# A hybrid attention layer on eight cores: first modulation chunk as column products, a late tanh, two single value products

## The chip, the cores and the metric

One Trainium2 chip, all 8 of its cores, one launch. Each core computes the output of its own 64 of the 512 tokens and reads all weights from memory itself; no data passes between cores. The metric is the device time of the slowest core in microseconds (us), as the median of several executions. Engines: TensorE (PE), VectorE (DVE), ScalarE (ACT), GpSimd (POOL), and SyncE (SP), whose queue issues the large transfers.

## The reference

```
shift, scale, gate = split(silu(c) @ w_ada + b_ada, 3)          # D_MODEL = 1024, one row c
h    = rms_norm(x, g_pre) * (1 + scale) + shift                  # x: 512 x 1024
proj = h @ w_in
fq, fk, fv, ff, fz, nq, kc, vc, ks, vs, kw, vw, ng, nz = split(proj)
y_fox = fox_attention(heads(fq), heads(fk), heads(fv), cumsum(log_sigmoid(ff + b_forget))) * silu(fz)
gates = sigmoid(ng)                                              # three weights for each of 8 heads
y_nsa = (gates[0]*compressed + gates[1]*selected + gates[2]*window attention of rope(nq)) * silu(nz)
return x + gate * rms_norm(concat(y_fox, y_nsa) @ w_out, g_post)
```

Everything is float32. There are 8 forgetting heads and 8 sparse heads of 64; with 512 tokens, selected and window attention both see every earlier token.

## The kernel before

**Staging.** The program is written by hand for each engine, with semaphores; every engine works through its own list in order. SP fills 11 slots of `raw` (up to 512 KB each) in the order of the list `UNITS`; a slot is refilled once its last reader has signalled (`released`). The list begins `ada 0, ada 1, w6 0, ada 2, ada 3, w6 1, ...`: for each of 8 chunks c of 128 model columns two halves of the modulation weights and one piece of `w_in`. Then come `wq`, `w2nd`, `w1k`, `w1v`, `fv`, `gate`, `wz`, `wo`. Accurate float32 products are made from a high and a low part: ACT rounds (`high(n)`, L387, makes `w_hi`), POOL subtracts (`low(n)`, L343, makes `w_lo`), and PE does three products (L881 to L883). `high` and `low` take the 24 pieces in one order; `n` = 8 to 11 are the first four pieces of `w2nd`.

**The head.** PE sums the squares of x; DVE and POOL turn them into reciprocal roots (`root_done` counts two pairs of token blocks), and PE spreads them over the partitions (`spread_roots`, L896). For each chunk c, `ada_half(c, 0)` and `ada_half(c, 1)` (L905) multiply silu(c), broadcast to 32 columns as the stationary operand, with 256 moving weight columns, four products a half. The result lies in rows; so `ada_copy` (DVE, L569) copies it out of PSUM, `columns` (PE, L924) transposes it, and `modulation` (DVE, L586 to L590) reduces it to a shift and a scale for each partition. With these ACT makes `h_hi` (L393) and DVE `h32` and `h_lo` (L596, L599). The chunk's products follow on PE (L984, L988, L993 for chunks 0 and 1, `mm3` from chunk 2 on), with the modulation products of a later chunk between them. In front of the first chunk, and in its gaps, `keep_awake` (L931) issues products whose results nobody reads.

**The middle.** After chunk 7 PE makes this core's queries and the three gate values of each head (`own_tokens` L1024 and `gate_columns` L1018, bank 7), then the `w2nd` pieces (`value_tiles`, `fox_key_tiles`), with q transposes after piece 1 and `hidden(0)` (L1073) after piece 2. `hidden(0)` waits for the four blocks that POOL adds up after `low(11)` (`block_inputs`, L283), and for DVE's `q_low` (`q_cut`). In ACT's list stand, in this order: the quarter swaps of two key tiles (L407), the tanh of the gates (L420, waits for the last gate product), `high(8)` to `high(11)`, `q_bd` (L455, waits for the last query product), `high(12)`, `nk_high`, `q_high`. In DVE's list `rope_sum(T_KC)` (L634) is followed by the gates' half-and-half step (L656) and by the rotation of the queries (L659 to L664).

**The attention.** Twelve steps s: 8 sparse (N_NSA = 8; two steps share one group of score products `native_scores`, L1182), then 4 forgetting pairs. PE's list at step s: for even s from 2 on `native_scores(s)`; `transposes(s-1)` (L1208); for s < 8 the forget-head value product `fox_values(s)`; then the products of probabilities and values, `values` (L1227 for sparse steps, 32 recorded instructions for two steps):

```
                if s > N_NSA:
                    values(s - 1)
                elif s and s % 2 == 0:
                    values(s - 2)
                    values(s - 1)
```

`native_scores(2)` waits for DVE's maximum of step 1 (L828), `values(s)` for ACT's copy of the transposed probabilities (L495).

Of the kernel before, what the change touches and what calls it, by code (L numbers as in the profile page):

```python
# [19 lines left out]
ALU = mybir.AluOpType  # L20
ACT = mybir.ActivationFunctionType
# [3 lines left out]
P = 128  # L25
SEQ = 512
DM = 1024
HD = 64
OWN = SEQ // NCORES
NT = SEQ // P  # L30
KD = DM // P
# [24 lines left out]
V_C, V_GPRE, V_BSHIFT, V_BSCALE, V_PEK, V_PEV, V_END = 0, 8, 16, 24, 32, 64, 96  # L56
# [35 lines left out]
N_NSA = 2 * NPAIR  # L92
# [7 lines left out]
def core_program(nc, d):  # L100

    with ExitStack() as ctx:
# [6 lines left out]
        bank = [ctx.enter_context(nc.psum_tensor(f"bank{i}", [P, 512], F32)) for i in range(8)]  # L109
        ADA_BANK, MISC_BANK, RSTD_BANK, AWAKE_BANK = bank[6], bank[7], bank[5], bank[4]  # L110
        OWN_SUM, OWN_RSTD = MISC_BANK[0:OWN, 2 * P:2 * P + 1], MISC_BANK[:, 2 * P + OWN:2 * P + 2 * OWN]
        Q_BANK, NG_BANK, Z_BANK = bank[6], bank[7], bank[2]
# [24 lines left out]
        vecT = sb("vecT", [P, V_END])  # L137
# [6 lines left out]
        silc = sb("silc", [P, 2, KD])  # L144
        bscale1 = sb("bscale1", [P, KD])
        shift = sb("shift", [P, KD])
        amul = sb("amul", [P, KD])
        gates = sb("gates", [P, 12])
# [52 lines left out]
        with ExitStack() as ffs:  # L201
# [15 lines left out]
        ada_ready, ada_copied, col_ready, mod_done, xn_done = (sem(n) for n in (  # L217
            "ada_ready", "ada_copied", "col_ready", "mod_done", "xn_done"))
# [6 lines left out]
        q_used, ng_ready, ng_tanh, gates_done = (sem(n) for n in ("q_used", "ng_ready", "ng_tanh", "gates_done"))  # L225
# [145 lines left out]
        def _(act):  # L371
# [10 lines left out]
            def high(n):  # L382
                u = SPLIT[n]
                w = WIDTH[u[0]]
                act.wait_ge(raw_landed[UNIT[u] % NRAW], landed(u))
                wait_split_slot(act, n)
                act.activation(w_hi[:, n % NSPLIT, 0:w], raw[:, UNIT[u] % NRAW, 0:w], ACT.Copy).then_inc(hi_done, 1)  # L387
# [27 lines left out]
                    act.wait_ge(split_used, KD)  # L415
                act.activation(fk_hi[:, j, :], bank[T_FK0 + j][:, :], ACT.Copy).then_inc(acc_copied, 1)
            swap_quarters(T_KS)
            act.wait_ge(ng_ready, 1)
            for h in range(2):
                act.activation(gates[HD * h:HD * h + HD, :].rearrange("p (j g b) -> p g j b", j=2, g=2),  # L420
                               NG_BANK[0:OWN, 0:24].rearrange("p (g j a b) -> p a g j b", g=2, j=2, a=2)[:, h], ACT.Tanh,
                               scale=0.5).then_inc(ng_tanh, 1)
            high(8)
            high(9)
            high(10)
# [27 lines left out]
            for h in range(2):  # L453
                r = slice(HD * h, HD * h + HD)
                act.activation(q_bd[r, 0:NPAIR, HD * h:HD * h + HD],  # L455
                               Q_BANK[r, 0:256].rearrange("p (j e) -> p j e", j=NPAIR), ACT.Copy, scale=QSCALE)\
                   .then_inc(qfox_done, 1)
            high(12)
            nk_high(0)
            nk_high(1)  # L460
# [23 lines left out]
            for i in range(NPAIR):  # L484
                r = slice(NC * i, NC * i + NC)
                g = i % 2
# [57 lines left out]
        def _(dve):  # L544
# [21 lines left out]
            def ada_copy(c):  # L566

                dve.wait_ge(ada_ready, c + 1)
                dve.tensor_copy(ada_sb[:, :], ADA_BANK[:, 0:2 * P]).then_inc(ada_copied, 1)  # L569
# [3 lines left out]
            for m in range(NT):  # L573
                dve.tensor_tensor_reduce(out=sq_even[:, 0, 32 * m:32 * m + 32], in0=bank[0][:, 32 * m:32 * m + 32], in1=ident32[:, :],
                                         scale=1.0 / DM, scalar=EPS, op0=ALU.mult, op1=ALU.add,
# [5 lines left out]
                dve.tensor_tensor(xT[:, c, :], xT[:, c, :], rstd[:, :], ALU.mult).then_inc(xn_done, 1)  # L581

            def modulation(c):
                dve.wait_ge(col_ready, c + 1)

                link(dve.tensor_reduce(ada_col[:, :], MISC_BANK[:, 0:2 * P].rearrange("p (i j r) -> p i j r", i=2, j=4)[:, :, :, 0],  # L586
                                       AX_X, ALU.add))
                dve.tensor_scalar(shift[:, c:c + 1], ada_col[:, 0:1], vecT[:, V_BSHIFT + c:V_BSHIFT + c + 1], None,
                                  ALU.add).then_inc(mod_done, 1)
                dve.tensor_scalar(amul[:, c:c + 1], ada_col[:, 1:2], bscale1[:, c:c + 1],  # L590
                                  vecT[:, V_GPRE + c:V_GPRE + c + 1], ALU.add, ALU.mult).then_inc(mod_done, 1)
# [7 lines left out]
                dve.tensor_tensor(h_lo[:, c, :], h32[:, :], h_hi[:, c, :].bitcast(F32), ALU.subtract).then_inc(h_cut, 1)  # L599


            ada_copy(0)
            dve.wait_ge(rstd_ready, 1)
            dve.tensor_tensor(xT[:, 0, :], xT[:, 0, :], RSTD_BANK[:, :], ALU.mult).then_inc(xn_done, 1)
            for c in range(KD):
# [41 lines left out]
            for j in range(2):  # L647
# [4 lines left out]
            dve.wait_ge(acc_ready, T_VC + 1)  # L652
            block_inputs(dve, 1, bv_done)
            rope_sum(T_KC)
            dve.wait_ge(ng_tanh, 2)
            dve.tensor_scalar(gates[:, :], gates[:, :], 1.0, 0.5, ALU.add, ALU.mult).then_inc(gates_done, 1)  # L656
            dve.wait_ge(qfox_done, 2)
            q3 = Q_BANK[:, 256:512].rearrange("p (j e) -> p j e", j=NPAIR)
            dve.tensor_tensor(qa[:, :, :], q3, csq[:, 0, :].unsqueeze(1).to_broadcast([P, NPAIR, HD]), ALU.mult)  # L659
# [2 lines left out]
            link(dve.tensor_tensor(qb[:, :, 32:64], q3[:, :, 0:32],  # L662
                                   csq[:, 1, 32:64].unsqueeze(1).to_broadcast([P, NPAIR, 32]), ALU.mult))
            dve.tensor_tensor(q_n[:, :, :], qa[:, :, :], qb[:, :, :], ALU.add).then_inc(qnsa_done, 1)  # L664

            def q_low(half):
                dve.wait_ge(q_hi_done, half + 1)
# [148 lines left out]
            for s in range(NI):  # L816
                i, b = INST[s]
# [46 lines left out]
            for half in range(2):  # L864
                c = slice(256 * half, 256 * half + 256)
# [12 lines left out]
        def _(pe):  # L878
# [6 lines left out]
            def wait_raw(u):  # L885
                pe.wait_ge(raw_landed[UNIT[u] % NRAW], landed(u))
                return raw[:, UNIT[u] % NRAW, :]
# [12 lines left out]
            def ada_half(c, half):  # L900

                w = wait_raw(("ada", 2 * c + half))
                for j in range(4):
                    k = 4 * half + j
                    last = pe.matmul(ADA_BANK[32 * j:32 * j + 32, 0:2 * P], silc[:, 0, k:k + 1].to_broadcast([P, 32]),  # L905
                                     w[:, 256 * j:256 * j + 256], start=(half == 0), stop=(half == 1))
                return last

            def ada(c):

                pe.wait_ge(ada_copied, c)
                ada_half(c, 0)
                ada_half(c, 1).then_inc(ada_ready, 1)

            def columns(c):

                pe.wait_ge(ada_copied, c + 1)
                if c:
                    pe.wait_ge(mod_done, 2 * c)

                if c == 7:
                    pe.wait_ge(var_done, NT + 1)
                for i in range(2):
                    last = pe.transpose(MISC_BANK[:, i * P:i * P + P], ada_sb[:, i * P:i * P + P], ident)  # L924
                last.then_inc(col_ready, 1)

            def keep_awake(n):

                pe.wait_ge(fills_done, 3)
                for _ in range(n):  # L930
                    pe.matmul(AWAKE_BANK[:, 0:P], q_bd[:, 0, :], q_bd[:, 0, :], start=True, stop=True)  # L931
# [23 lines left out]
            for j in range(KD // 2):  # L955
# [3 lines left out]
                last = square_sums(sq_odd[:, j % 2, :], False, j == KD // 2 - 1)  # L959
# [4 lines left out]
                    last.then_inc(var_ready, 1)  # L964
            pe.wait_ge(ident_in, 16)
            pe.wait_ge(silc_done, 1)
            ada_half(0, 0)
            keep_awake(2)
            pe.wait_ge(root_done, 1)
            spread_roots(range(2))  # L970
            ada_half(0, 1).then_inc(ada_ready, 1)
            pe.wait_ge(root_done, 2)
            spread_roots(range(2, NT)).then_inc(rstd_ready, 1)
            columns(0)
            keep_awake(4)


            for c in range(2):
# [7 lines left out]
                s = wait_split(("w6", c))  # L986
# [5 lines left out]
                for i in range(6):  # L992
                    last = pe.matmul(bank[i][:, :], w_hi[:, s, i * P:i * P + P], h_lo[:, c, :], start=False, stop=False)  # L993
                last.then_inc(split_used, 1)
            ada(3)
            for c in range(2, KD):
                s = wait_split(("w6", c))
                pe.wait_ge(h_cut, c + 1)
                for i in range(6):
                    w = slice(i * P, i * P + P)  # L1000
# [33 lines left out]
            pe.wait_ge(own_done, 1)  # L1034
            pe.wait_ge(mod_done, 2 * KD)
            pe.wait_ge(ng_in, 16)
            pe.wait_ge(ada_copied, KD)
            for k in range(KD):
                last = gate_columns(k)
                if k == KD - 1:  # L1040
# [88 lines left out]
            for k in range(KD):  # L1129
                s = wait_split(("w2nd", k))  # L1130
# [181 lines left out]
            for s in range(NI):  # L1312
                if s >= N_NSA:
                    scores(s)
                elif s and s % 2 == 0:
                    native_scores(s)
                if s >= 1:
                    transposes(s - 1)
                if s == 0:
                    forget_transposes()  # L1320
                if s < N_NSA:
                    fox_values(s)
                if s == N_NSA:
                    compressed_products()
                    z_part(0)
                if s == N_NSA + 1:
                    z_part(2, 3)
                if s == N_NSA + 2:
                    native_transposes()
                    z_part(5, 6)  # L1330
                if s == N_NSA + 3:
                    gate_sum()
                if s == 1:
                    pe.wait_ge(c_prob, 1)
                    pe.wait_ge(pt_copied, 1)
                    pe.transpose(PT_BANK[:, 0:P], pc[:, :, :].rearrange("p i n -> p (i n)"), ident).then_inc(pcT_ready, 1)

                if s > N_NSA:
                    values(s - 1)
                elif s and s % 2 == 0:  # L1340
                    values(s - 2)
                    values(s - 1)
                if s == N_NSA:
                    z_part(1)
                if s == N_NSA + 1:
                    z_part(4)
                if s == N_NSA + 2:
                    z_part(7)
# [127 lines left out]
```

## Time and profile before

| | |
|---|---|
| median of 3 executions | 174.56 us (174.32 to 175.22) |
| the profiled execution | 174.08 us, span of its slowest core 172.2 us (core 0; the others 170.8 to 171.9) |
| busy, core 0 | PE 158.5 us (92%), PE weight loads 113.6, DVE 92.0, ACT 65.5, POOL 49.3 |
| moved | 39.83 MB, mean 231 GB/s |
| granted TensorE clock, mean | 0.992 on core 0, 0.986 to 0.999 over the cores |

The span runs from the first to the last instruction of a core; the 1.9 us between 172.2 and 174.08 lie around it. PE is the engine that has most to do, so what counts is the time in which it has nothing to do, and what ended each such gap. Times of day below are in us from the start of the core's span.

### The profile page before, as it was taken

To read this page: it belongs to the slowest core of one execution; us is meant where nothing else is said; L and a number is where in the kernel's file an instruction comes from. 1 tells how busy PE (TensorE), PEld (TensorE's weight loads), DVE (VectorE), ACT (ScalarE), POOL (GpSimd) and SP (SyncE) were. 2 spreads that over 40 slices of the span, in tenths; PEclk is the share of its full clock that TensorE was granted. 3 is DMA by queue.
4 is the path that set the end of the run, shared out by engine and by line. 5 is a ranking of instruction groups with operands and counts; after the bars stand their busy time and mean duration, and the time that the engine had idled before them with its cause. 6 is when DMAs were issued, how large, how long until landed. Compare 5 with 4: busy or idle time off the path is not lost.

```text
span 172.2 us, 3143 instructions; the slowest of 8 cores (170.8 to 172.2 us)
## 1 busy us (share of the span) xinstructions
PE 158.5 (92%) x1217; PEld 113.6 (66%) x1217; DVE 92.0 (53%) x188; ACT 65.5 (38%) x129; POOL 49.3 (29%) x44
## 2 busy tenths in 40 slices
PE   6777799999899999969999999989999999999990
PEld 6553666666576784358789888668787876546650
DVE  0332954756554569948891026896792467115412
ACT  3140431333322158154222154459737252235020
POOL 3003444432242303299983050323242000000001
PEclk9999999999999999999999999999999999999996
DMA  4999999999999995999657385033843899995001
GB/s 75 249 300 301 357 330 330 310 292 301 283 356 334 346 329 195 252 253 317 241 157 192 92 293 187 0 124 122 300 143 111 241 263 314 346 330 219 0 4 63
DMA packets 15135, 39.83 MB, mean 231 GB/s; under 512 B 3088, under 2 KB 3600, under 8 KB 15120
## 3 DMA queue, kind: packets, MB, share of 16 engines
q1 hardware_dynamic: 14832, 39.51, 72.8%
q8 instruction: 10, 0.16, 0.4%
q10 hardware_dynamic: 288, 0.11, 0.4%
q14 instruction: 5, 0.04, 0.1%
HBM read 39.35 MB, written 0.26 MB: 230 GB/s over the span
## 4 chain that ended last, share of the span: by engine, by line
PE 42%; issue 24%; DMA 13%; POOL 7%; SPq 6%; DVE 3%; ACT 2%; POOLq 0%; DVEq 0%; ACTq 0%
DMA raw<-in_ada 13%; PE bank L881 8%; PE bank L883 8%; PE bank L882 8%; PE bank L1024 4%; POOL B L283 4%; POOL w_lo L343 3%; SPq L299 3%; PE bank L905 3%; PE bank L1073 2%; PE bank L984 2%; SPq L293 2%; PE bank L1182 2%; PE bank L1208 1%; PE bank L1227 1%
## 5 line engine op out<-in xcount | busy, mean ns | idle before, releaser
L343 POOL TENSOR_TENSOR w_lo<-raw,w_hi 128x768 fp32r<-128x768 f32 (+2 forms) x24 | 36.7, 1536 | 55.9 <-ACT w_hi L387 55.8
L881 PE MATMUL bank<-w_hi,h_hi 128*128 128x264 f32 (+1 forms) x64 | 23.0, 359 | 1.6 <-POOL w_lo L343 1.6
L387 ACT ACTIVATE w_hi<-raw 128x768 fp32r<-128x768 f32 (+2 forms) x24 | 16.5, 698 | 18.9 <-DMA raw<-in_w 16.0
L881 PE MATMUL bank<-h_hi,w_hi 128*128 128x512 f32 x52 | 21.7, 417 | 0.0
L882 PE MATMUL bank<-w_lo,h_hi 128*128 128x264 f32 (+1 forms) x64 | 21.6, 338 | 0.0
L883 PE MATMUL bank<-w_hi,h_lo 128*128 128x264 f32 (+1 forms) x64 | 21.6, 337 | 0.0
L883 PE MATMUL bank<-h_hi,w_lo 128*128 128x512 f32 x52 | 20.5, 394 | 0.0
L882 PE MATMUL bank<-h_lo,w_hi 128*128 128x512 f32 x52 | 20.4, 392 | 0.0
L1024 PE MATMUL bank<-raw,h_own 128*64 128x512 f32 x64 | 16.1, 608 | 0.0
L881 PEld LDWEIGHTS bank<-w_hi,h_hi 128*128 128x128 f32 x64 | 12.1, 189 | 4.3 <-POOL w_lo L343 2.5
L495 ACT ACTIVATE pT<-bank 128x512 f32<-128x512 f32 x12 | 7.2, 598 | 18.4 <-PE bank L1208 18.3
L883 PEld LDWEIGHTS bank<-w_hi,h_lo 128*128 128x128 f32 x64 | 12.0, 188 | 1.3
L882 PEld LDWEIGHTS bank<-w_lo,h_hi 128*128 128x128 f32 x64 | 12.1, 189 | 1.0
L393 ACT ACTIVATE h_hi<-xT,shift,amul 128x512 fp32r<-128x512 f32 x8 | 6.5, 818 | 15.6 <-DVE amul L590 15.6
L881 PEld LDWEIGHTS bank<-h_hi,w_hi 128*128 128x128 f32 x52 | 9.8, 188 | 3.5 <-issue 2.1
L883 PEld LDWEIGHTS bank<-h_hi,w_lo 128*128 128x128 f32 x52 | 9.8, 188 | 2.2
L367 POOL TENSOR_TENSOR rstd_o<-ssq,mhalf 128x1 f32<-128x1 f32 x1 | 0.6, 552 | 36.6 <-DVE ssq L869 36.6
L882 PEld LDWEIGHTS bank<-h_lo,w_hi 128*128 128x128 f32 x52 | 9.8, 189 | 1.4
L905 PE MATMUL bank<-raw,silc 128*32 128x256 f32 x128 | 9.0, 386 | 1.3 <-DMA raw<-in_ada 1.3
L931 PE MATMUL bank<-q_bd 128*128 128x128 f32 x48 | 8.7, 342 | 1.6 <-POOL q_bd L329 1.6
L770 DVE SCALAR_TENSOR_TENSOR gacc<-raw,silc,gacc 128x1024 f32<-128x1024 f32 x7 | 10.1, 1449 | 0.1
L931 PEld LDWEIGHTS bank<-q_bd 128*128 128x128 f32 x48 | 7.7, 246 | 2.6 <-POOL q_bd L329 1.6
(204 smaller groups left out, 259.7 us busy)
## 6 DMA issues: line engine op xcount, KB each, us to landing
raw<-in_ada SPq DMA_DIRECT2D x16, 512.0 KB, 13.9
raw<-in_wq SPq DMA_DIRECT2D x8, 512.0 KB, 14.6
raw<-in_gate SPq DMA_DIRECT2D x8, 512.0 KB, 3.8
raw<-in_wz SPq DMA_DIRECT2D x8, 512.0 KB, 7.5
raw<-in_wo SPq DMA_DIRECT2D x8, 512.0 KB, 9.7
raw<-in_w SPq DMA_DIRECT2D x8, 384.0 KB, 13.1
raw<-in_w2nd SPq DMA_DIRECT2D x8, 260.0 KB, 9.0
raw<-in_fv SPq DMA_DIRECT2D x8, 256.0 KB, 5.0
```

What stands on the lines that cost most here:

```text
L283: eng.tensor_tensor(B[HD * par:HD * par + HD, which, :, g, :], src, pe, ALU.add).then_inc(done, 1)
L343: pool.tensor_tensor(w_lo[:, s, 0:w], raw[:, UNIT[u] % NRAW, 0:w], w_hi[:, s, 0:w].bitcast(F32), ALU.subtract).then_inc(split_done, 1)
L387: act.activation(w_hi[:, n % NSPLIT, 0:w], raw[:, UNIT[u] % NRAW, 0:w], ACT.Copy).then_inc(hi_done, 1)
L393: act.activation(h_hi[:, c, :], xT[:, c, :], ACT.Identity, bias=shift[:, c:c + 1], scale=amul[:, c:c + 1])\
L495: act.activation(pT[:, s % 2, :], PT_BANK[:, :], ACT.Copy).then_inc(pt_copied, 1)
L770: dve.scalar_tensor_tensor(gacc[:, :], src, silc[:, 0, k:k + 1], gacc[:, :], ALU.mult, ALU.add)\
L881: pe.matmul(dst, l_hi, r_hi, start=start, stop=False)
L882: pe.matmul(dst, l_hi, r_lo, start=False, stop=False)
L883: return pe.matmul(dst, l_lo, r_hi, start=False, stop=stop)
L905: last = pe.matmul(ADA_BANK[32 * j:32 * j + 32, 0:2 * P], silc[:, 0, k:k + 1].to_broadcast([P, 32]), w[:, 256 * j:256 * j + 256], start=(h ...
L931: pe.matmul(AWAKE_BANK[:, 0:P], q_bd[:, 0, :], q_bd[:, 0, :], start=True, stop=True)
L1024: last = pe.matmul(dst[HD * h:HD * h + HD, :], h_own[:, k, :], w[:, 512 * h:512 * h + 512], start=(k == 0), stop=(k == KD - 1))
```

## The change

Five edits, of which the first three are in the head. (1) The shift and the scale of chunk 0 are made as columns by `first_columns`: the weights are stationary (128 x 128), silu(c) is the single moving column, 8 products a half (16 recorded instructions, as float32 takes two each), straight into column 0 of banks 6 and 7. The copy, the transposes and the reduction go for chunk 0; DVE adds the biases straight from PSUM, and semaphore counts shift by one. (2) Both `spread_roots` stand in front of half b of chunk 0. (3) The two `keep_awake` products between half a and the first spread go (four recorded instructions); the four behind stay. (4) ACT's tanh of the gates moves from in front of `high(8)` to behind `q_bd`, and DVE's half-and-half step behind the rotation of the queries. (5) `values(0)` is issued in step 1 and `values(1)` alone in step 2; before, both were issued in step 2.

```diff
@@ ACT
             swap_quarters(T_KS)
-            act.wait_ge(ng_ready, 1)
-            for h in range(2):
-                act.activation(gates[...], NG_BANK[...], ACT.Tanh, scale=0.5).then_inc(ng_tanh, 1)
             high(8)
...
                    .then_inc(qfox_done, 1)
+            act.wait_ge(ng_ready, 1)
+            for h in range(2):
+                act.activation(gates[...], NG_BANK[...], ACT.Tanh, scale=0.5).then_inc(ng_tanh, 1)
             high(12)
@@ DVE
             def modulation(c):
-                dve.wait_ge(col_ready, c + 1)
+                if c == 0:
+                    dve.wait_ge(ada_ready, 1)
+                    dve.tensor_scalar(shift[:, 0:1], bank[6][:, 0:1], vecT[:, V_BSHIFT:V_BSHIFT + 1], None, ALU.add).then_inc(mod_done, 1)
+                    dve.tensor_scalar(amul[:, 0:1], bank[7][:, 0:1], bscale1[:, 0:1], vecT[:, V_GPRE:V_GPRE + 1],
+                                      ALU.add, ALU.mult).then_inc(mod_done, 1)
+                    return
+                dve.wait_ge(col_ready, c)
...
-            ada_copy(0)
             dve.wait_ge(rstd_ready, 1)
...
             rope_sum(T_KC)
-            dve.wait_ge(ng_tanh, 2)
-            dve.tensor_scalar(gates[:, :], gates[:, :], 1.0, 0.5, ALU.add, ALU.mult).then_inc(gates_done, 1)
             dve.wait_ge(qfox_done, 2)
...
             dve.tensor_tensor(q_n[:, :, :], qa[:, :, :], qb[:, :, :], ALU.add).then_inc(qnsa_done, 1)
+            dve.wait_ge(ng_tanh, 2)
+            dve.tensor_scalar(gates[:, :], gates[:, :], 1.0, 0.5, ALU.add, ALU.mult).then_inc(gates_done, 1)
@@ PE
+            def first_columns(half):
+                w = wait_raw(("ada", half))
+                for i in range(2):
+                    for j in range(4):
+                        k = 4 * half + j
+                        last = pe.matmul(bank[6 + i][:, 0:1], w[:, 256 * j + P * i:256 * j + P * i + P], silc[:, 0, k:k + 1],
+                                         start=(k == 0), stop=(k == KD - 1))
+                return last
...
-            ada_half(0, 0)
-            keep_awake(2)
+            first_columns(0)
             pe.wait_ge(root_done, 1)
             spread_roots(range(2))
-            ada_half(0, 1).then_inc(ada_ready, 1)
             pe.wait_ge(root_done, 2)
             spread_roots(range(2, NT)).then_inc(rstd_ready, 1)
-            columns(0)
+            first_columns(1).then_inc(ada_ready, 1)
             keep_awake(4)
...
-                if s > N_NSA:
+                if s in (1, 2) or s > N_NSA:
                     values(s - 1)
                 elif s and s % 2 == 0:
```

## Rows read from the trace of the kernel before

**Rows 1.** Timeline, PE, core 0: start, us; in brackets idle before, releaser.
```profile
47.36 0.64 PE L905 MATMUL bank<-raw,silc 128*32 128x256 f32 x8 [0.46 <-DMA raw<-in_ada]
...
74.78 0.39 PE L881 MATMUL bank<-w_hi,h_hi 128*128 128x264 f32 x1 [1.59 <-POOL w_lo L343]
85.24 1.97 PE L1073 MATMUL bank<-raw,B 128*62 128x128 f32 x32 [0.42 <-POOL B L283]
...
113.99 0.50 PE L1182 MATMUL bank<-nk_hi,q_hi 64*128 64x512 f32 x2 [0.51 <-DVE negm L828]
```

**Rows 2.** Chain that ended last, 35 to 48 us: start, us, what.
```profile
35.89 11.43 DMA raw<-in_ada
```

**Rows 3.** Timeline, PE, the head of core 0.
```profile
14.23 0.64 PE L905 MATMUL bank<-raw,silc 128*32 128x256 f32 x8 [0.25 <-DMA raw<-in_ada]
...
16.61 0.64 PE L905 MATMUL bank<-raw,silc 128*32 128x256 f32 x8 [0.63 <-DMA raw<-in_ada]
17.18 0.71 PE L896 MATMUL bank<-kon,rstd_col 128*128 128x128 f32 x4
...
20.18 0.47 PE L984 MATMUL bank<-h_hi,w_hi 128*128 128x512 f32 x1 [0.98 <-ACT h_hi L393]
```

**Rows 4.** Timeline of the head of core 0, ACT and DVE.
```profile
17.85 0.84 ACT L387 ACTIVATE w_hi<-raw 128x768 fp32r<-128x768 f32 x1 [5.69 <-DMA raw<-in_w]
...
18.86 0.27 DVE L590 TENSOR_SCALAR amul<-ada_col,bscale,vecT 128x1 f32<-128x1 f32 x1
```

**Rows 5.** Timeline, PE weight loads, near the end of core 0.
```profile
167.08 0.30 PEld L1366 LDWEIGHTS bank<-ssq,kon 128*128 128x128 f32 x2 [0.39 <-ACT o_sb L539]
```

**Rows 6.** Timeline, PE, core 5.
```profile
14.94 0.64 PE L905 MATMUL bank<-raw,silc 128*32 128x256 f32 x8 [0.53 <-DMA raw<-in_ada]
...
20.16 0.47 PE L984 MATMUL bank<-h_hi,w_hi 128*128 128x512 f32 x1 [0.98 <-ACT h_hi L393]
...
46.22 1.07 PE L905 MATMUL bank<-raw,silc 128*32 128x256 f32 x16
```

**Rows 7.** Spans of the cores: the span, mean granted clock.
```profile
core 5: 171.5 us, clock 0.999
```

**Rows 8.** Timeline, ACT, core 0, 65 to 76 us.
```profile
65.90 2.43 ACT L407 ACTIVATE t_swap<-bank 32x512 f32<-32x512 f32 x4
72.33 0.38 ACT L420 ACTIVATE gates<-bank 64x12 f32<-64x12 f32 x2 [4.00 <-PE bank L1018]
72.73 2.21 ACT L387 ACTIVATE w_hi<-raw 128x520 fp32r<-128x520 f32 x4
74.85 0.77 ACT L455 ACTIVATE q_bd<-bank 64x256 f32<-64x256 f32 x2
```

**Rows 9.** DMA issues begun from 53.6 to 53.7 us: size, us to landing.
```profile
raw<-in_w2nd SPq DMA_DIRECT2D x1, 260.0 KB, 13.9
```

**Rows 10.** Timeline, POOL, core 0, 68 to 86 us.
```profile
68.47 1.27 POOL L349 TENSOR_TENSOR t_swap<-t_swap,cs 128x512 f32<-128x512 f32 x1 [2.66 <-ACT t_swap L407]
73.44 5.28 POOL L343 TENSOR_TENSOR w_lo<-raw,w_hi 128x520 fp32r<-128x520 f32 x4 [3.70 <-ACT w_hi L387]
78.68 6.51 POOL L283 TENSOR_TENSOR B<-k,vecT 64x496 f32<-64x496 f32 x4
```

**Rows 11.** Timeline, DVE, core 0, 72 to 111 us.
```profile
72.02 0.69 DVE L634 TENSOR_TENSOR k<-k,t_swap 128x512 f32<-128x512 f32 x1
...
77.46 1.80 DVE L634 TENSOR_TENSOR k<-k,t_swap 128x512 f32<-128x512 f32 x1
...
82.29 1.02 DVE L670 SCALAR_TENSOR_TENSOR q_lo<-bank,q_hi 128x512 fp32r<-128x512 f32 x2 [1.32 <-ACT q_hi L431]
...
110.66 1.18 DVE L739 TENSOR_SCALAR pcs<-pcs 128x4 f32<-128x4 f32 x1
```

**Rows 12.** Timeline, PE, core 0, the first value products.
```profile
118.21 1.15 PE L1227 MATMUL bank<-vnf,pT 128*64 128x64 f32 x32
```

**Rows 13.** Busy us by engine in one stage; last: granted clock, DMA share, GB/s.
```profile
14.00:20.20 6.20, 4.37 (x39) 3.06 (x39) 3.15 (x14) 1.82 (x3) 2.80 (x3) 1.00 1.01 318
```

More of the change, by code:

```diff
@@ L417, in _ @@
             swap_quarters(T_KS)
-            act.wait_ge(ng_ready, 1)
-            for h in range(2):
-                act.activation(gates[HD * h:HD * h + HD, :].rearrange("p (j g b) -> p g j b", j=2, g=2),
-                               NG_BANK[0:OWN, 0:24].rearrange("p (g j a b) -> p a g j b", g=2, j=2, a=2)[:, h], ACT.Tanh,
-                               scale=0.5).then_inc(ng_tanh, 1)
             high(8)
@@ L457, in _ @@
                    .then_inc(qfox_done, 1)
+            act.wait_ge(ng_ready, 1)
+            for h in range(2):
+                act.activation(gates[HD * h:HD * h + HD, :].rearrange("p (j g b) -> p g j b", j=2, g=2),
+                               NG_BANK[0:OWN, 0:24].rearrange("p (g j a b) -> p a g j b", g=2, j=2, a=2)[:, h], ACT.Tanh,
+                               scale=0.5).then_inc(ng_tanh, 1)
             high(12)
@@ L907, in ada_half @@
                 return last
+            def first_columns(half):
[6 more added lines that the diff above has]
+                return last
             def ada(c):
-                pe.wait_ge(ada_copied, c)
+                if c == 1:
+                    pe.wait_ge(mod_done, 2)
+                else:
+                    pe.wait_ge(ada_copied, c - 1)
                 ada_half(c, 0)
@@ L915, in columns @@
             def columns(c):
-                pe.wait_ge(ada_copied, c + 1)
-                if c:
-                    pe.wait_ge(mod_done, 2 * c)
+                pe.wait_ge(ada_copied, c)
+                pe.wait_ge(mod_done, 2 * c)
                 if c == 7:
@@ L1036, in _ @@
             pe.wait_ge(ng_in, 16)
-            pe.wait_ge(ada_copied, KD)
+            pe.wait_ge(ada_copied, KD - 1)
             for k in range(KD):
```

## The prediction, made before the change was run

> **What bounds the kernel now.** I read the table of busy times first: PE works for 158.5 of 172.2 us. So the question for each edit is whether it shortens PE's list or closes a gap in it. I then read the timeline of PE for every gap behind the head [rows 1]. There are four that this change can touch: 0.46 us at 47.36, waiting for half b of the modulation weights of chunk 6 to land; 1.59 us at 74.78, waiting for the low part of the first `w2nd` piece; 0.42 us at 85.24, waiting for POOL's blocks; 0.51 us at 113.99, waiting for DVE's maximum. Third, the chain of waits, to see what stands behind the first gap: the transfer was issued at 35.89 and took 11.43 us to land [rows 2]. It sat in a queue that never ran dry; in the head the DMA share is 1.01 [rows 13]. Its landing time, 47.3, is set by the bytes in front of it, not by PE. Last, the timelines of PE, ACT, DVE and POOL in the head [rows 3, 4] and from 65 to 86 us [rows 8, 10, 11], and core 5, whose PE shows no gap in front of its products at 46.22 [rows 6].
>
> **The head: what the first column costs.** Before, half a of chunk 0 takes 0.64 us, half b as much [rows 3], and behind b come a copy, two transposes and a reduction, until DVE ends the scale at 18.86 + 0.27 = 19.13 [rows 4]. PE starts the first real product at 20.18, after ACT's `h_hi`. After, each half is 16 recorded instructions with a 128-column stationary operand and one moving column. The nearest row is the sum near the end of the kernel, of the same form: two loads of 128 columns in 0.30 us, each 0.19 long, so one starts every 0.11 us [rows 5]. That makes 16 x 0.11 = 1.76 us a half where 0.64 stood. The copy, transposes and reduction that go are worth about the same. On core 0: half a 14.23 to 15.99; both spreads, eight instructions, some 0.9 us by the 0.71 of four, of which 0.27 is the tail of the last [rows 3], to 16.9 (half b has landed by 16.61); half b to 16.9 + 15 x 0.11 + 0.27 = 18.8; DVE's two steps, 0.5 with their waits, 19.3. That is 0.2 us later than 19.13. On core 5 the spread and half b were not waited for in this way: half a began at 14.94 and the first product at 20.16 [rows 6]. There: 14.94 + 1.76 = 16.7, spreads 17.6, half b 19.5, DVE 20.0. Before, core 5's scale was ready at about 19.1, if it lay 1.05 ahead of the first product as on core 0: 0.9 us later. The bounds: a load might cost no more than in the value products, 32 loads of 64 columns in 1.15 us [rows 12], so 0.07 for 128 columns. Then core 0 would have its scale at 18.5, and `h_hi` could still not begin before ACT has made `w_hi`, 17.85 + 0.84 = 18.69 [rows 4], so 0.5 us earlier at best; core 5 would win 0.3. From the other side 0.13 us a load adds 0.3 a half: 0.8 later on core 0, 1.5 on core 5. I take 0.11, the row of the same form.
>
> What is that worth at the end? On core 0, nothing either way, up to a loss of 0.46: everything PE does from 20 to 47 us moves with the head, and then it waits for a transfer that lands at 47.3 whatever PE did [rows 1, 2]. An earlier head turns the gap of 0.46 into 0.96, a head later by 0.2 into 0.26. On core 5, with no gap there, the full 0.9 us are lost. It has 171.5 us now [rows 7], 0.7 less than core 0, so it comes to be the slowest by 0.2. The later release of the two first slots moves no landing, for 11 transfers are queued. The spread in front of b hides x's first normalisation, which is off the path. The two fillers that go cost nothing in time; what they held up is a rival.
>
> **The tanh.** ACT has its quarters swapped at 65.90 + 2.43 = 68.33. Then it waits 4.00 us for the last gate product, does the tanh at 72.33, and only at 72.73 copies four `w2nd` pieces in 2.21 us [rows 8]. The first of them landed at 53.6 + 13.9 = 67.5 [rows 9]. With the tanh out of the way ACT copies them from 68.4 to 70.6. POOL is free at 68.47 + 1.27 = 69.74 and takes 5.28 / 4 = 1.32 for a piece [rows 10]: the first low part is there at 71.1, the fourth at 75.0. PE arrives at 74.78 - 1.59 = 73.19 and goes straight on. **Gain 1.59 us.** Behind the four, POOL's blocks (6.51 us [rows 10]) then end at 81.5. PE arrives at `hidden(0)` at 85.24 - 0.42 - 1.59 = 83.23, so this gap goes too. **Gain 0.42 us.** Should piece 11 have landed late, the bound is its old copy, done by 74.94: low part 76.3, blocks 82.8, still ahead of 83.23.
>
> What is late next? `hidden(0)` also waits for DVE's `q_low`, whose end was 82.29 + 1.02 = 83.31. ACT's `q_bd` ended at 75.62; now ACT is idle when the last query product ends at 73.2, so it ends at 74.1 [rows 8]. DVE took 83.31 - 75.62 = 7.69 us from there; now it ends at 81.8 plus the gates' step that is put between. POOL works beside it: the same addition takes 0.69 us at 72.02, where POOL is idle, and 1.80 at 77.46 beside POOL [rows 11]. So the addition at 72.02 becomes 1.80 as well, to 73.8, in the shade of `q_bd`. And the gates' step, next to nothing alone, may cost up to the 1.18 of a step on four columns beside POOL [rows 11]: `q_low` ends between 82.0 and 83.0. That is 0.2 to 1.2 us ahead of PE, so I count nothing, but the margin is thin. The Trainium skill has a rule for just this (GPSIMD Engine Reference, Specifications): GpSimd shares its SBUF interface with VectorE and collides with VectorE instructions that have two SBUF inputs or run in a two-port mode. The two durations of the addition agree with it. By it the gates' step, a one-input instruction in SBUF, collides too, which is the 83.0 end of my bound; the sum stays the same by the rule and by the row.
>
> ACT's tanh itself (0.38 us [rows 8]) now stands between `q_bd` and `high(12)`, which waits for its own landing anyway. The gates are read only in the attention.
>
> **Two single value products.** PE arrives at `native_scores(2)` at 113.99 - 0.51 = 113.48 and waits for a maximum. The 16 instructions of `values(0)` are half of 1.15 us [rows 12], 0.57. Put there they fill the gap and overshoot it by 0.06; in step 2 the same 0.57 are gone. Its operands are there: the copy of the probabilities is two steps of ACT back. **Gain 0.51 us.** The bounds are 0.4 (a second start of such a group costs some 0.1) and 0.57.
>
> **The sum.** On core 0: 172.2 - 1.59 - 0.42 - 0.51 = 169.7. On core 5: 171.5 + 0.9 - 2.5 = 169.9. The slowest goes from 172.2 to 169.9, 2.3 us less; the profiled execution from 174.08 to 171.8; and as it lies 0.5 below the median shown, the median from 174.56 to **172.3 us**. From there to the end PE is dense, and every transfer and copy is released by steps that move along.
>
> **The rivals.** (B) The column products are cheap. Core 5 wins 0.3 instead of losing 0.9, core 0 stays the slowest, 172.0. For it: the value products load 64 columns in 0.036 us [rows 12]. Against it: the row of the same form, 0.11 [rows 5]. The Trainium skill (TensorE: Matmul & The Clock Gate, Back-to-back issue gap) puts products of up to 64 moving columns at a floor of about 25 ns; by it alone a half would be an estimated 16 x 25 = 400 ns, and no run here shows that for 128-column weights. (C) DVE becomes the wait at `hidden(0)`: the gates' step and the additions collide with POOL for longer, or POOL's blocks, now beside other DVE work, do. Each microsecond behind 83.23 is lost; with 0.5 us the time is 172.8, with the whole 0.42 + 1.59 it is 174.3. Against it stand the margins of 0.2 and 1.7 us. (D) The maximum is not the only wait at `native_scores(2)`, or the extra group costs what it fills: 172.8. (E) The tanh's move does nothing, as the copies wait for their transfers instead: 174.3. The landing at 67.5 speaks against it [rows 9]. (F) The other side, slower: the clock. In the head PE is busy 4.37 of 6.20 us, at a granted clock of 1.00, which is the 2.4 GHz level [rows 13]. Fillers go and half the rest becomes one-column work. If the clock drops to 1.2 GHz there, the products behind 20.2 us, dense, take twice their time: each microsecond of work costs one more. The gain of 2.3 and what is left of core 0's gap, 0.3, are used up from 2.6 us of work, and 5 us of work done so would give 172.3 + 5 - 0.3 = 177. Against it: the four instructions that go are few, and eight stay right in front of the first product; gaps of the same size lie in the head already.
>
> **How the numbers follow.** A change under 0.5% (0.87 us) can't be told from none here. My sum 0.60, own range 171.7 to 172.8. B 0.09. C 0.11, half of it below 173.2. D 0.08. E 0.04. F 0.08, of it 0.05 slower and the rest within the gain. Faster than 173.7: 0.60 + 0.09 + 0.09 + 0.08 + 0.01 = 0.87; the same: 0.02 of C, 0.04 of E, 0.02 of F, 0.08; slower 0.05. The range 171.5 to 173.2 holds A, B, D and half of C, less the tails, a little over 8 in 10; it covers the bounds of the head (core 5 between 168.7 and 170.5, so 172.0 to 172.9).
>
> **What would show it.** In the profile after: the 16 instructions of a half last 1.8 to 2.0 us; the first product on core 5 starts near 21.0, on core 0 near 20.4; the gap near 47.3 on core 0 is still there, near 0.3, and ends at the same time; no gap at 73.2 and none in front of `hidden(0)` near 83.2, whose start lies 2.0 earlier than 85.24; four copies on ACT near 68.4; the addition of 0.69 grown to 1.8; no gap at `native_scores(2)`; from there to the end 2.5 us earlier on core 0. It would be wrong if the gap near 47 closed, if a clock below 1.00 stood in the head, or if `hidden(0)` waited for `q_low`.

## The result: 0.9% slower, where 1.3% faster was predicted

The changed kernel takes 176.41 us (median of 22 runs) against 174.87 for the kernel before, timed beside it 22 times. The ratio is 1.0088, with a 95% interval of 1.0066 to 1.0109. The profiled execution took 175.77 us. Some executions ran in a slower state, with a lower clock on some of the cores, and the ratios and mean clocks in this text leave them out. The spans and the clocks of its cores come first, since the slowest core sets the time. Before, the clocks were 0.986 to 0.999; now no core reaches 0.981.

```profile
core 0: 172.8 us, clock 0.959
core 1: 173.9 us, clock 0.961
core 2: 171.4 us, clock 0.978
core 3: 172.2 us, clock 0.977
core 4: 170.3 us, clock 0.977
core 5: 172.4 us, clock 0.969
core 6: 172.5 us, clock 0.970
core 7: 172.2 us, clock 0.980
```

The page of the changed kernel (slowest core, 1) shows in two lines what happened: PE is busy for 165.5 us, 7.0 more than before, and in the row of its clock, in 40 slices of the span, the five slices from 8.7 to 30 us (each 4.35 us long) stand at 6, 8, 5, 5 and 8 tenths. (The 158.5 us before were those of core 0, then the slowest.)

```profile
PE 165.5 (95%) x1227; PEld 121.5 (70%) x1227; DVE 87.7 (50%) x186; ACT 64.4 (37%) x129; POOL 51.5 (30%) x44
...
PEclk9968558999999999999999999999999999999999
```

**The head.** Timeline of PE, core 1, changed kernel, the answer to [rows 3]:

```profile
15.05 1.92 PE L920 MATMUL bank<-silc,raw 128*128 128x1 f32 x16 [0.37 <-DMA raw<-in_ada]
16.83 2.05 PE L901 MATMUL bank<-kon,rstd_col 128*128 128x128 f32 x8
18.67 3.41 PE L920 MATMUL bank<-silc,raw 128*128 128x1 f32 x16
21.94 2.05 PE L948 MATMUL bank<-q_bd 128*128 128x128 f32 x8
23.65 2.91 PE L999 MATMUL bank<-h_hi,w_hi 128*128 128x512 f32 x6
```

Half a (the first row) takes 1.92 us, as forecast for a full clock. Half b is the same work and takes 3.41. What follows is slow too: six products of chunk 0 in 2.91 us, where the kernel with wide columns, shown below, needs 1.63. The first real product starts at 23.65; on this core it was 18.65 before. The cause stands in the next view: busy us by engine in stretches of core 1, with the granted clock third from the right.

```profile
12.00:15.05 3.05, 2.68 (x39) 1.68 (x38) 1.10 (x7) 0.68 (x2) 0.00 (x0) 0.76 0.99 325
15.05:18.67 3.62, 3.62 (x25) 3.62 (x25) 0.23 (x6) 0.84 (x1) 1.91 (x3) 0.75 0.99 335
18.67:23.65 4.98, 4.98 (x26) 4.98 (x25) 1.75 (x5) 1.03 (x2) 1.27 (x1) 0.50 1.01 350
23.65:26.48 2.83, 2.83 (x8) 1.79 (x7) 1.18 (x2) 0.99 (x2) 1.76 (x1) 0.50 0.98 299
26.48:32.41 5.93, 5.93 (x38) 3.93 (x37) 2.83 (x7) 1.55 (x2) 0.94 (x2) 0.95 0.99 308
32.41:50.00 17.59, 17.59 (x125) 12.00 (x125) 9.42 (x26) 4.68 (x7) 8.26 (x4) 1.00 1.01 306
```

The clock is 0.50, the 1.2 GHz level, from half b of chunk 0 until behind the first real products. It falls already in the stretch before, of half a and the spreads, whose mean is 0.75; there PE is listed busy for 3.62 of 3.62 us, and in the next one for 4.98 of 4.98, so it did not fall because PE stood idle in them. (Core 1 also had a low stretch ahead of half a, 0.76 from 12 us, as cores 0, 2 and 4 had; the other four had none.) On all eight cores the clock falls between the start of half a and the first real product. The Trainium skill (TensorE: Matmul & The Clock Gate, The HAM clock gate) says that a hardware block sets the clock at one of two values by how busy PE has been. The two values agree. That it goes by how busy PE has been can't be read off the profile's busy times here: they are full where the clock falls.

DVE and ACT behind it, core 1, changed kernel, answering [rows 4]. The scale is ready at 22.52, `h_hi` starts at 22.62; neither engine is late by itself.

```profile
22.25 0.27 DVE L587 TENSOR_SCALAR amul<-bank,bscale,vecT 128x1 f32<-128x1 f32 x1
```
```profile
22.62 0.81 ACT L393 ACTIVATE h_hi<-xT,shift,amul 128x512 fp32r<-128x512 f32 x1 [4.57 <-DVE amul L587]
```

**Behind the head.** Timeline of PE, core 1, changed kernel: the places of [rows 1] behind the query stage. None has a gap any more, and the gap near 47 us is gone on all cores.

```profile
77.46 0.39 PE L886 MATMUL bank<-w_hi,h_hi 128*128 128x264 f32 x1
...
87.37 1.97 PE L1088 MATMUL bank<-raw,B 128*62 128x128 f32 x32
...
115.52 0.69 PE L1242 MATMUL bank<-vnf,pT 128*64 128x64 f32 x16
116.14 0.50 PE L1197 MATMUL bank<-nk_hi,q_hi 64*128 64x512 f32 x2
```

ACT, POOL and DVE there, one fence each, answering [rows 8], [rows 10] and [rows 11]: ACT copies the four pieces straight after the swaps, and the tanh comes behind `q_bd`; POOL has its blocks at 85.84 and DVE its `q_low` at 85.63, when PE comes to `hidden(0)` at 87.37.

```profile
70.24 2.42 ACT L407 ACTIVATE t_swap<-bank 32x512 f32<-32x512 f32 x4
72.69 2.22 ACT L387 ACTIVATE w_hi<-raw 128x520 fp32r<-128x520 f32 x4
77.64 0.78 ACT L450 ACTIVATE q_bd<-bank 64x256 f32<-64x256 f32 x2 [2.73 <-PE bank L1039]
78.44 0.38 ACT L455 ACTIVATE gates<-bank 64x12 f32<-64x12 f32 x2
```
```profile
74.05 5.51 POOL L343 TENSOR_TENSOR w_lo<-raw,w_hi 128x520 fp32r<-128x520 f32 x4
79.52 6.32 POOL L283 TENSOR_TENSOR B<-k,vecT 64x496 f32<-64x496 f32 x4
```
```profile
76.36 0.77 DVE L639 TENSOR_TENSOR k<-k,t_swap 128x512 f32<-128x512 f32 x1
...
79.76 1.26 DVE L669 TENSOR_SCALAR gates<-gates 128x12 f32<-128x12 f32 x1
80.94 0.68 DVE L639 TENSOR_TENSOR k<-k,t_swap 128x512 f32<-128x512 f32 x1
81.54 1.78 DVE L687 TENSOR_TENSOR k<-k,t_swap 128x512 f32<-128x512 f32 x1
...
84.61 1.02 DVE L675 SCALAR_TENSOR_TENSOR q_lo<-bank,q_hi 128x512 fp32r<-128x512 f32 x2 [1.29 <-ACT q_hi L426]
```

**The account.** I split PE's timeline of every core at the same five products. Each stage behind the head has the same length on all eight cores, to 0.03 us:

| stage | before | after | difference | forecast |
|---|---|---|---|---|
| to the query products, mean of 8 cores | 64.37 | 67.82 | +3.45 | |
| the same, slowest core of each profile (0; 1) | 65.17 | 69.51 | +4.34 | +0.2 (core 0) |
| queries to first `w2nd` product | 9.61 | 7.94 | -1.67 | -1.59 |
| to `hidden(0)` | 10.45 | 9.91 | -0.54 | -0.42 |
| to `native_scores(0)` | 22.11 | 22.11 | 0 | 0 |
| to PE's last product, the second half of the output's sum of squares (gap at `native_scores(2)` in it) | 60.36 | 59.94 | -0.42 | -0.51 |

Behind the head 2.63 us were won, where 2.52 were forecast. The head took back 4.34 on the slowest core: 172.2 + 4.34 - 2.63 = 173.9, the span measured. Not all of what the head took back is the change's doing: half a itself starts at 14.71 on the mean of the cores, where it started at 14.06, and up to there the two kernels are the same. So the question is only the head: what takes the clock down, the one-column products, the two fillers that went, or the order of the spreads?

### The profile page after: what moved, and what is told of

Its sections match the earlier page's. It is cut to its first block, busy times and chain, and to the rows that moved or that the text cites. A ratio compares the mean times of both kernels' runs of the same rounds, so it can differ in the third digit from the quotient of the medians.

```text
span 173.9 us, 3161 instructions; the slowest of 8 cores (170.3 to 173.9 us)
## 1 busy us (share of the span) xinstructions
PE 165.5 (95%) x1227; PEld 121.5 (70%) x1227; DVE 87.7 (50%) x186; ACT 64.4 (37%) x129; POOL 51.5 (30%) x44
## 4 chain that ended last, share of the span: by engine, by line
PE 66%; issue 22%; DMA 6%; SPq 2%; ACT 1%; POOL 1%; DVE 0%; POOLq 0%; ACTq 0%
PE bank L886 13%; PE bank L888 12%; PE bank L887 12%; DMA raw<-in_ada 6%; PE bank L1039 4%; PE bank L910 4%; PE bank L920 3%; PE bank L999 2%; PE bank L1088 2%; PE bank L1003 2%; SPq L293 2%; PE bank L1223 2%; PE bank L1008 2%; PE bank L1197 2%; PE bank L1242 1%
## 5 line engine op out<-in xcount | busy, mean ns | idle before, releaser
L343 POOL TENSOR_TENSOR w_lo<-raw,w_hi 128x768 fp32r<-128x768 f32 (+2 forms) x24 | 39.1, 1635 | 53.3 <-ACT w_hi L387 53.2
L888 PE MATMUL bank<-h_hi,w_lo 128*128 128x512 f32 x52 | 20.4, 393 | 0.0
L887 PE MATMUL bank<-h_lo,w_hi 128*128 128x512 f32 x52 | 20.4, 392 | 0.0
L948 PE MATMUL bank<-q_bd 128*128 128x128 f32 x44 | 10.0, 405 | 1.6 <-POOL q_bd L329 1.6
L948 PEld LDWEIGHTS bank<-q_bd 128*128 128x128 f32 x44 | 9.0, 304 | 2.5 <-POOL q_bd L329 1.6
L833 DVE CUSTOM_DVE_ANT_0 prob<-bank,mask_n 128x512 f32<-128x512 f32 x8 | 5.5, 685 | 5.1 <-PE bank L1197 5.1
```

Source lines behind the costliest of these rows:

```text
L343: pool.tensor_tensor(w_lo[:, s, 0:w], raw[:, UNIT[u] % NRAW, 0:w], w_hi[:, s, 0:w].bitcast(F32), ALU.subtract).then_inc(split_done, 1)
L833: dve.tensor_tensor_reduce(out=prob[:, s % 2, :], in0=S_BANK[s % 2][:, :], in1=mask_n[:, :], scale=1.0, scalar=-NEG, op0=ALU.add, op1=ALU.min,
L887: pe.matmul(dst, l_hi, r_lo, start=False, stop=False)
L888: return pe.matmul(dst, l_lo, r_hi, start=False, stop=stop)
```

## The experiments

Theory 1: the column products, with one moving column each, don't keep PE's clock up. Rivals: the fillers that went (2), the order of the spreads (3), or simply the longer work of the head (4). Ratios are to the kernel before, run on the same chip, with their 95% intervals. "Clock" is the mean over the cores and executions; the changed kernel has 0.970, the kernel before 0.989 to 0.992.

**Edits 4 and 5 alone, the old head** (late_tanh_two_pv): the tanh, the gates' step and the two value products as in the change; nothing of the head.

> The head as before, with only the late tanh and the two single value products. If the head alone costs (all theories below), this gains what was predicted for these two edits: 1.59 + 0.42 + 0.51 = 2.5 us, so about 172.3 us, clock 0.99 on every core. If instead these two edits bring a new wait that the trace after does not show because the head is so late, the gain is under 1.5 us.

0.985 (0.981 to 0.989), clock 0.988. The stages behind the head have on the mean the lengths of the changed kernel, to 0.01 us. So the gain forecast for these edits is real, and the whole loss is the head's.

**The head alone** (head_only): edits 1 to 3 with the tanh and the value products as before.

> Only the head's edits (one-column products, both spreads in front of half b, no fillers); the tanh and the value products stand as in the kernel before. The stages behind the head differ between the kernel before and the changed one by 1.67 + 0.54 + 0.42 = 2.63 us. If the parts add up, this is the changed kernel plus 2.6 us: ratio 1.0088 + 0.015 = 1.024, mean clocks 0.96 to 0.98, first real product at 21 to 24 us. If the late head takes part of what the other edits give, the ratio is 1.015 or less.

1.019 (1.010 to 1.027), clock 0.969. The two parts add, as far as the time can tell: 0.985 x 1.019 = 1.003, with the head's interval 0.995 to 1.012, which holds 1.0088. It rests on four executions and its interval holds the 1.015 of the other expectation as well. The stages decide: behind the head they are those of the kernel before (9.61 and 10.45 us), and the query products start at 67.65, where the changed kernel has 67.82; so the late head took nothing from the other edits. Stretches of core 0 of this kernel, with half b in the second:

```profile
15.00:18.50 3.50, 3.50 (x29) 3.50 (x30) 0.69 (x1) 0.84 (x1) 1.31 (x2) 0.87 1.00 334
18.50:24.00 5.50, 5.50 (x21) 5.03 (x22) 2.25 (x5) 2.03 (x3) 1.89 (x2) 0.50 1.00 326
```

**The fillers taken from the rows** (rows_no_fillers): the first experiment's kernel, with one more edit.

```diff
             ada_half(0, 0)
-            keep_awake(2)
             pe.wait_ge(root_done, 1)
```

> As late_tanh_two_pv, but without the two filler products behind half a; chunk 0 still made in rows. Theory 1 (the one-column products are what lets the clock fall): the clock stays at 0.99 and the time is that of late_tanh_two_pv within 0.3 us. Theory 2 (the fillers held the clock): mean clock about 0.97, time 2 to 4 us above late_tanh_two_pv.

0.986 (0.982 to 0.989), clock 0.990. Without the two fillers no loss shows against the first experiment, on the same chip. Rival 2 falls.

**The fillers given back to the columns** (columns_with_fillers): the changed kernel, with one more edit.

```diff
             first_columns(0)
+            keep_awake(2)
             pe.wait_ge(root_done, 1)
```

> The changed kernel with the two filler products put back behind half a. Theory 1: the clock still falls on nearly all cores (0.96 to 0.98), time 175.5 to 176.5. Theory 2: clock 0.99, time about 172.5.

1.006 (1.003 to 1.010), clock 0.972. It stays slow. Timeline and stretches of its core 0: the fillers (L948, x4) run, the clock is 1.00 up to 17 us, and then falls all the same; half b takes 3.41 us. Core 3 is an exception: its clock stays at 1.00 from half a on, half b takes 1.84 us, and its span of 170.4 us is the shortest of the eight. The fall is thus very likely behind one-column products, not certain. Over the profiles of the three kernels that have them, it begins between half a and the first real product on 22 of 24 cores (and on one more 0.2 us behind that product); over the ten profiles of all others, on 2 of 80.

```profile
15.41 1.92 PE L920 MATMUL bank<-silc,raw 128*128 128x1 f32 x16 [0.81 <-DMA raw<-in_ada]
17.19 0.69 PE L948 MATMUL bank<-q_bd 128*128 128x128 f32 x4
17.71 1.67 PE L901 MATMUL bank<-kon,rstd_col 128*128 128x128 f32 x8
19.18 3.41 PE L920 MATMUL bank<-silc,raw 128*128 128x1 f32 x16
```
```profile
12.00:17.00 5.00, 3.59 (x51) 2.76 (x51) 1.23 (x9) 0.63 (x1) 1.37 (x2) 1.00 1.02 314
17.00:24.00 7.00, 7.00 (x38) 7.00 (x39) 1.64 (x4) 1.72 (x3) 1.82 (x1) 0.57 1.00 338
```

**The order of the spreads, with rows** (rows_spreads_first): the first experiment's kernel, fillers kept, with both spreads in front of half b.

```diff
             spread_roots(range(2))
-            ada_half(0, 1).then_inc(ada_ready, 1)
             pe.wait_ge(root_done, 2)
             spread_roots(range(2, NT)).then_inc(rstd_ready, 1)
+            ada_half(0, 1).then_inc(ada_ready, 1)
```

> late_tanh_two_pv with both spreads in front of half b, chunk 0 in rows. The order alone should neither lower the clock nor change the time: ratio 0.985 to 0.987. If the order of the spreads had a part in the fall of the clock, mean clocks near 0.97 and a ratio above 0.99.

0.988 (0.983 to 0.993), clock 0.990. Rival 3 falls. (On core 6, the slowest, `hidden(0)` waited 0.72 us for DVE's `q_low`; see the tanh alone.)

**The same columns, made 128 wide** (wide_columns): the changed kernel, no filler back. silu(c) is broadcast, so that each product has 128 moving columns instead of one; all 128 result columns are equal, and DVE reads column 0 as in the change. The number of instructions, the weights and the order stay.

```diff
-    last = pe.matmul(bank[6 + i][:, 0:1], w[...], silc[:, 0, k:k + 1],
+    last = pe.matmul(bank[6 + i][:, 0:P], w[...], silc[:, 0, k:k + 1].to_broadcast([P, P]),
```

> The changed kernel with silu(c) broadcast to 128 moving columns in the products of chunk 0, all equal, of which one column of the result is read; no fillers. Theory 1: a product with 128 moving columns is work, the clock holds at 0.99, each half still takes 1.8 to 2.0 us because loads come every 0.11 us, the first product starts at 20.4 to 21, time 172.3 to 172.9. Theory 2 (the fillers): clock about 0.97, time 175.5 to 176.5. Theory 3 (the head is late by its longer chain, clock or not): time above 174.

0.986 (0.983 to 0.990), clock 0.990. This decides it: only the width of the moving operand differs from the changed kernel, and 2.2% come back. Timeline and stretches of core 0:

```profile
14.45 2.02 PE L920 MATMUL bank<-silc,raw 128*128 128x128 f32 x16 [0.82 <-DMA raw<-in_ada]
16.32 1.05 PE L901 MATMUL bank<-kon,rstd_col 128*128 128x128 f32 x8
17.21 1.95 PE L920 MATMUL bank<-silc,raw 128*128 128x128 f32 x16
19.00 1.05 PE L948 MATMUL bank<-q_bd 128*128 128x128 f32 x8
20.65 1.63 PE L999 MATMUL bank<-h_hi,w_hi 128*128 128x512 f32 x6 [0.60 <-ACT h_hi L393]
```
```profile
15.00:18.50 3.50, 3.50 (x34) 3.50 (x33) 0.69 (x1) 0.84 (x1) 1.19 (x2) 1.00 1.05 345
18.50:20.60 2.10, 1.55 (x14) 1.36 (x13) 0.95 (x3) 0.90 (x2) 1.15 (x1) 1.00 0.91 298
```

Halves of 2.02 and 1.95 us: 128 columns cost what one costs, since the loading of the weights sets the pace. In the stretch up to 18.50 PE is busy throughout, as on core 1 of the changed kernel from 15.05 on, but at 1.00. PE's weight loads are listed busy for 3.50 of 3.50 us there too. Rival 4, the longer work, falls with it as the main cause. What it is worth, the means over the cores of the three profiles show:

| | before | wide columns | changed |
|---|---|---|---|
| half a starts | 14.06 | 14.40 | 14.71 |
| from there to the first real product | 5.43 | 6.20 | 7.54 |
| from there to the query products | 44.88 | 45.00 | 45.58 |
| query products start | 64.37 | 65.60 | 67.82 |

So of the 3.45 us that the head lost, 0.65 lie ahead of half a, where the kernels are the same: that much a profile differs from the next. (The first experiment has the old head, and starts its query products at 65.52.) Of the 2.8 behind it, 0.9 are work and order, which wide columns have too, and 1.9 the width. The time, set by the slowest core, lost more than the mean core: 1.0088 against 0.986 is some 4 us.

**The tanh alone** (tanh_only):

> Only the tanh and the gates' step moved. By the prediction's sum: 1.59 + 0.42 = 2.0 us less than before, ratio 0.9885; no gap in front of the first w2nd product nor in front of hidden(0), the gap of 0.51 in front of native_scores(2) still there. Rival C of the prediction (DVE's q_low becomes the wait at hidden(0)): a gap with DVE as its releaser, ratio 0.991 or above.

0.988 (0.985 to 0.992), 172.42 us against 174.59. Both first gaps close, on the stages 7.94 and 9.91, but the second not on every core. This is core 1, in front of `hidden(0)` (the first 14 of its 32 products), and what ACT waited for:

```profile
83.28 0.98 PE L1073 MATMUL bank<-raw,B 128*62 128x128 f32 x14 [0.82 <-DVE q_lo L670]
```
```profile
79.80 0.64 ACT L387 ACTIVATE w_hi<-raw 128x520 fp32r<-128x520 f32 x1 [5.96 <-DMA raw<-in_w2nd]
```

Here ACT's `q_hi`, behind a `high` whose transfer was late, held DVE's `q_low`. It is the wait that rival C names, but not by its cause: DVE had been done with its additions since 78.3. Here it struck on one core of eight and not on the slowest; in the run with the spreads first it struck on the slowest, in the same way (ACT waited 5.86 us for its transfer there).

**The two value products alone** (pv_only):

> Only values(0) in step 1 and values(1) in step 2. By the prediction's sum: 0.5 us less, ratio 0.997, the gap in front of native_scores(2) gone, those of 1.59 and 0.42 still there. Rival D: no change, ratio 1.000.

1.001 (0.998 to 1.004). The gap is gone in the profile, 0.42 us of the stage with it on all eight cores, which is 0.24%. The time shows no gain: the lower end of the interval is 0.998, just above the 0.997 that was expected. That the edit is worth its 0.4 us rests on the profile's stages alone.

**A repeat of the kernel before** (columns_only). The kernel run under this name held none of the edits, so what was expected of it was not tried; its time is a measure of the noise.

> Only the head's edits (one-column products, both spreads in front of half b, no fillers). If the parts add up, this is the changed kernel plus 2.5 us: ratio 1.0088 + 0.0143 = 1.023, clock 0.96 to 0.98, and the gap near 47 us closed since PE is later than the transfer. If a late head takes away part of what the late tanh gives, it is closer to 1.015.

0.9997 (0.997 to 1.003), clock 0.991.

**More fillers early** (more_early_fillers): the first experiment's kernel, with four filler products in place of two between the sums of squares, ahead of half a.

> late_tanh_two_pv with four filler products instead of two in each gap of the square sums. If the one core in three whose clock fell near 8 to 10 us there (0.972 to 0.976 in that profile, first product at 21.1 to 22.9 instead of 19.1 to 20.3) is what makes its slowest core, then with denser early work all cores keep 0.99, the slowest core is near 170 and the median falls by 0.5 to 1.0 us to about 172.3 on the scale of that run, ratio 0.980. If the fillers only delay the sums, the ratio is 0.985 or above.

0.985 (0.982 to 0.988). Every core now has a clock of 0.991 or more in the profile, and over the executions none is under 0.985, against 15% of the cores of the kernel before on the same chip (33% in the first experiment, on another chip). The time is no better than in the first experiment, so my forecast missed. Timeline of core 3: with an early first product (18.79) the gaps in front of the transfers grow.

```profile
18.79 1.63 PE L984 MATMUL bank<-h_hi,w_hi 128*128 128x512 f32 x6 [0.98 <-ACT h_hi L393]
34.63 0.64 PE L905 MATMUL bank<-raw,silc 128*32 128x256 f32 x8 [0.25 <-DMA raw<-in_ada]
45.99 0.64 PE L905 MATMUL bank<-raw,silc 128*32 128x256 f32 x8 [0.56 <-DMA raw<-in_ada]
47.81 0.64 PE L905 MATMUL bank<-raw,silc 128*32 128x256 f32 x8 [1.19 <-DMA raw<-in_ada]
```

Its query products start at 65.62; core 7 of the same run, with its first product at 20.31 and no such gap, starts them at 64.63. An early head is worth nothing where the transfers set the pace.

**A later head** (later_head): the first experiment's kernel with `keep_awake(12)` in place of `keep_awake(4)` in front of the first chunk.

> late_tanh_two_pv with 12 instead of 4 filler products behind the transposes of chunk 0, which pushes the first real product back by about 0.85 us at a full clock. Theory (the transfers near 47 us set the pace): where a core has a gap there, the gap takes the delay up; the query stage then starts where it did, and the ratio stays within 0.003 of late_tanh_two_pv (0.985 to 0.988). Rival (PE's own list sets the pace): 0.85 us more, ratio 0.990.

0.986 (0.981 to 0.991). Counted from half a the first product came 0.5 us later (6.15 against 5.67), but half a began earlier, so it came on average at 20.80 against 20.59: the head was hardly later, and the run says nothing on what a later head costs.

## Why the prediction was wrong, step by step

**The step that failed** is the weight given to rival F: "the four instructions that go are few, and eight stay right in front of the first product". It weighed the loss of fillers, which is harmless (rows_no_fillers), and not the other half of F, "half the rest becomes one-column work". That half is the cause: with the fillers back the clock still falls, with 128 moving columns and no filler back it stays. The head was priced at full clock, +0.2 us on core 0 and +0.9 on core 5. The first product came 2.8 us later on the mean of the cores (22.25 against 19.5, of it 0.65 ahead of half a), and the query products 3.45 later. F's own price, 177 us, was near the 176.4 measured, but partly by luck: the 5 us at half clock in it were picked, and it let the clock fall only behind 20.2 us, where it fell on core 1 before half b and made that half 1.5 us longer. Its chance, 0.08, of it 0.05 for slower, was the error. The nearest rows could have warned: the one-column sum of [rows 5] gave the duration of the form at full clock, and no row of before had such work going on for microseconds. That was an unknown with no bound from the trace, and it should have had more weight.

**Right in the head:** the duration at full clock, 1.92 us a half (forecast 1.76 plus the tail, "1.8 to 2.0"), so rival B was rightly small. With the wide columns, which keep the clock, the first product comes 6.20 us behind the start of half a on core 0 and on core 5; forecast were 20.4 - 14.23 = 6.2 and 21.0 - 14.94 = 6.1. So the sum of the head stands for a full clock. What it could not carry over is which core is the slowest: half a begins between 13.2 and 17.2 us, from core to core and profile to profile, with no edit in front of it. Wrong there: the gap near 47.3 on core 0 was to stay near 0.3 and is gone, as PE now comes later than the transfer. That was named as one of the signs of a miss, and so was a clock below 1.00.

**Right behind the head:** the gap in front of `w2nd`, 1.67 us for 1.59; the gap in front of `hidden(0)`, 0.54 for 0.42; the value products, 0.42 for 0.51, at the lower bound. Rivals D and E fell. Rival C did not strike in the changed kernel: `q_low` was 1.7 us ahead, not 0.2 to 1.2, since the additions took 0.77 and 0.68 us where 1.80 each was allowed for, while the gates' step did take 1.26, just over its bound of 1.18. `q_low` waited for ACT's `q_hi` now as before ([rows 11]). The prediction noted that ACT's `high(12)` waits for its own landing, but not that `q_high` stands behind it in ACT's list; that is the wait that showed on single cores of other runs. Had the head held its clock, the sum would have stood: wide_columns has 0.986 and the forecast is 172.3 / 174.56 = 0.987.

## What to carry over

Work of PE that moves few columns may cost nothing in instructions and still bring the clock down for the dense work behind it. In a stretch of it, read the granted clock of the stretch, not the busy share, and where weight loading sets the pace anyway, try the moving operand broadcast to the full width: here a half took 1.95 to 2.05 us instead of 1.92, and 2.2% came back. An edit in the head should be tried apart from edits further back, as their sum hides both. The old head with the late tanh and the two single value products is faster than both kernels, 0.985, and the wide columns with the late tanh, 0.986, are no better than it: making the first chunk as columns won nothing.

## What the runs showed of the hardware that was not expected

- A product of one moving column with 128 columns of weights takes as long as one of 128 columns: 16 in 1.92 against 1.95 to 2.05 us, both at clock 1.00. At clock 0.50 the 16 of one column take 3.41.
- The clock fell to 0.50 while PE was listed busy without a break (core 1, from 15.05 us on). In the three kernels with one-column products the mean clock was 0.969 to 0.972; in all others, 0.988 to 0.994.
- The rows kernels lose the clock as well on some cores: in the first experiment cores 2, 4 and 6 have 0.972 to 0.976 and their first product at 21.1 to 22.9 us, against 19.1 to 20.3 on the others. What starts this there was not tried beyond the early fillers, with which no core showed it in 48 core executions.
- The same addition on DVE took 0.69 or 1.80 us before, and 0.77, 0.68 and 1.78 now, all but the first beside POOL's work; a step on 12 columns took 0.17 us alone and 1.26 beside POOL. The Trainium skill (GPSIMD Engine Reference, Specifications) says that instructions with two inputs in SBUF collide with GpSimd. The 1.80 and 1.78 agree, the 0.77 and 0.68 show no cost of it; what decides between them was not taken apart here. Of an instruction with one input that section of the Trainium skill says the same only for a two-port mode; which mode the gates' step ran in, no row shows, so its 1.26 neither bears out nor refutes what the prediction drew from it.
